# Full-precision products of a hybrid attention layer gathered into fewer groups on TensorE, and a first stage whose high part is made by ScalarE

## What was changed

The first stage:
- x comes without the core's own columns, which come later in a transfer of their own; the identity comes over ScalarE's queue, the other constants later.
- The sums of squares are products of 128 columns in four column groups; even and odd chunks are no longer added first. The counts of `keep_awake` products change.
- VectorE multiplies x by the inverse root (`normalise`) ahead of the columns of shift and scale. ScalarE makes the high part from that with scale and bias in one operation; VectorE makes h in full (`h32`) and subtracts.
- In chunks 0 and 1 the products hi by hi come first, without waiting for the low parts; then `ada`, then the two other parts.
- From chunk 2 on `columns` stands directly beside `ada`.

The loop: `native_scores` of the next even step, and `scores` of step 8, stand right behind `fox_values`, in front of the transposes and the product with V. ScalarE copies the transposed compressed probabilities (`pcT`) ahead of the exponential and the weight cut of step 1. Each `gate_add` comes one step later.

```diff
-                sp.dma_start(xT[:, k0:k1, :], d["xT"][:, k0:k1, :]).then_inc(x_in[i], 16)
-            sp.dma_start(kon[:, :], d["consts"]).then_inc(kon_in, 16)
+                sp.dma_start(xT[:, k0:k1, :], d["xT"][:, k0:k1, 0:SEQ]).then_inc(x_in[i], 16)
             for n, u in enumerate(UNITS):
                 if n >= NRAW:
                     sp.wait_ge(*released[UNITS[n - NRAW]])
...
+                if u == ("w6", 2):
+
+                    sp.wait_ge(var_done, NT)
+                    sp.dma_start(x_own[:, :, :], d["xT"][:, :, SEQ:XW]).then_inc(xo_in, 16)
                 if u == ("w6", 5):
+                    sp.dma_start(kon[:, P:K_END], d["consts"][:, P:K_END]).then_inc(kon_in, 16)
...
+            link(pool.tensor_tensor(rstd_col[:, 0:NT], ones[:, 0:NT], mhalf[:, 0:NT], ALU.pow))
...
+            act.dma_start(ident, d["consts"][:, 0:P]).then_inc(ident_in, 16)
...
             def own_high(c):
-                act.activation(h_own[:, c, :], xT[:, c, SEQ:XW], ACT.Identity, bias=shift[:, c:c + 1])\
+                act.wait_ge(xo_done, 1)
+                act.activation(h_own[:, c, :], x_own[:, c, :], ACT.Identity, bias=shift[:, c:c + 1], scale=amul[:, c:c + 1])\
                    .then_inc(own_done, 1)
 
+            act.wait_ge(xn_done, 1)
+            act.activation(rstd[:, :], RSTD_BANK[:, :], ACT.Copy).then_inc(rstd_done, 1)
             for c in range(KD):
-                if c != 1:
-                    high(c)
-                if c == 1:
+                high(c)
+                act.wait_ge(xn_done, c + 1)
+                act.wait_ge(mod_done, 2 * c + 2)
+                act.activation(h_hi[:, c, :], xT[:, c, :], ACT.Identity, bias=shift[:, c:c + 1], scale=amul[:, c:c + 1])\
+                   .then_inc(h_hi_done, 1)
+                if c == 3:
+                    act.wait_ge(xo_in, 16)
+                    act.activation(sq_odd[:, 0, :].rearrange("p (k t) -> p k t", k=KD), x_own[:, :, :], ACT.Square)\
+                       .then_inc(osq_own, 1)
+                elif c == 5:
                     act.wait_ge(rstd_ready, 2)
-                    act.activation(rstd[:, SEQ:XW], OWN_STAT[:, OWN:2 * OWN], ACT.Copy).then_inc(rstd_done, 1)
-                act.wait_ge(xm_done, c + 1)
-                act.activation(h_hi[:, c, :], xT[:, c, 0:SEQ], ACT.Identity, bias=shift[:, c:c + 1])\
-                   .then_inc(h_hi_done, 1)
-                if c == 0:
-                    act.activation(rstd[:, 0:SEQ], RSTD_BANK[:, :], ACT.Copy).then_inc(rstd_done, 1)
-
-                    act.wait_ge(x_in[XPIECE[KD - 1]], 16)
-                    act.wait_ge(sq_added, 3)
-                    act.activation(sq_even[:, 0, :].rearrange("p (k t) -> p k t", k=KD), xT[:, :, SEQ:XW], ACT.Square)\
-                       .then_inc(osq_own, 1)
-                    high(1)
-                elif c == 1:
-                    act.wait_ge(xo_done, 1)
-                    own_high(0)
-                    act.wait_ge(xo_done, 2)
-                    own_high(1)
-                else:
-                    own_high(c)
+                    act.activation(rstd_own[:, :], OWN_RSTD, ACT.Copy).then_inc(rstd_done, 1)
+                elif c >= 6:
+                    for k in range(4 * (c - 6), 4 * (c - 5)):
+                        own_high(k)
...
+                if s == 1:
+                    act.wait_ge(pcT_ready, 1)
+                    act.activation(pcT[:, :], PT_BANK[:, 0:P], ACT.Copy).then_inc(pcT_copied, 1)
...
-                if s == 1:
-                    act.wait_ge(pcT_ready, 1)
-                    act.activation(pcT[:, :], PT_BANK[:, 0:P], ACT.Copy).then_inc(pcT_copied, 1)
...
+            dve.wait_ge(ident_in, 16)
+            link(dve.tensor_reduce(ident32[:, :], ident.rearrange("p (g t) -> p t g", g=4), AX_X, ALU.add))
...
-                    dve.wait_ge(sq_summed, j - 1)
-                x_odd = xT[:, 2 * j + 1, 0:SEQ]
-                if j == KD // 2 - 1:
-                    dve.tensor_tensor(o, x_odd, x_odd, ALU.mult).then_inc(sq_added, 1)
-                else:
-                    link(dve.tensor_tensor(o, x_odd, x_odd, ALU.mult))
-                    dve.wait_ge(sq_done, j + 1)
-                    dve.tensor_tensor(o, o, sq_even[:, j % 2, :], ALU.add).then_inc(sq_added, 1)
+                    dve.wait_ge(sq_summed, 2 * j - 2)
+                x_odd = xT[:, 2 * j + 1, :]
+                dve.tensor_tensor(sq_odd[:, j % 2, :], x_odd, x_odd, ALU.mult).then_inc(odd_done, 1)
...
-            def modulate(c):
+            def normalise(c):
+                dve.wait_ge(rstd_done, 1)
+                dve.tensor_tensor(xT[:, c, :], xT[:, c, :], rstd[:, :], ALU.mult).then_inc(xn_done, 1)
+
+            def modulation(c):
                 dve.wait_ge(col_ready, c + 1)
 
                 link(dve.tensor_reduce(ada_col[:, :], MISC_BANK[:, 0:2 * P].rearrange("p (i j r) -> p i j r", i=2, j=4)[:, :, :, 0],
                                        AX_X, ALU.add))
                 dve.tensor_scalar(shift[:, c:c + 1], ada_col[:, 0:1], vecT[:, V_BSHIFT + c:V_BSHIFT + c + 1], None,
-                                  ALU.add)
-                link(dve.tensor_scalar(amul[:, c:c + 1], ada_col[:, 1:2], bscale1[:, c:c + 1],
-                                       vecT[:, V_GPRE + c:V_GPRE + c + 1], ALU.add, ALU.mult))
-                if c == 0:
-                    dve.wait_ge(rstd_ready, 1)
-                    dve.scalar_tensor_tensor(xT[:, 0, 0:SEQ], xT[:, 0, 0:SEQ], amul[:, 0:1], RSTD_BANK[:, :], ALU.mult,
-                                             ALU.mult).then_inc(xm_done, 1)
-                    return
-                w = SEQ if c == 1 else XW
-                dve.wait_ge(rstd_done, 1 if c == 1 else 2)
-                dve.scalar_tensor_tensor(xT[:, c, 0:w], xT[:, c, 0:w], amul[:, c:c + 1], rstd[:, 0:w], ALU.mult, ALU.mult)\
-                   .then_inc(xm_done, 1)
+                                  ALU.add).then_inc(mod_done, 1)
+                dve.tensor_scalar(amul[:, c:c + 1], ada_col[:, 1:2], bscale1[:, c:c + 1],
+                                  vecT[:, V_GPRE + c:V_GPRE + c + 1], ALU.add, ALU.mult).then_inc(mod_done, 1)
 
             def cut_h(c):
+                dve.wait_ge(mod_done, 2 * c + 2)
+                dve.wait_ge(xn_done, c + 1)
+                dve.tensor_scalar(h32[:, :], xT[:, c, :], amul[:, c:c + 1], shift[:, c:c + 1], ALU.mult, ALU.add).then_inc(h32_done, 1)
+                dve.wait_ge(h32_done, c + 1)
                 dve.wait_ge(h_hi_done, c + 1)
-                dve.scalar_tensor_tensor(h_lo[:, c, :], xT[:, c, 0:SEQ], shift[:, c:c + 1], h_hi[:, c, :].bitcast(F32),
-                                         ALU.add, ALU.subtract).then_inc(h_cut, 1)
-
+                dve.tensor_tensor(h_lo[:, c, :], h32[:, :], h_hi[:, c, :].bitcast(F32), ALU.subtract).then_inc(h_cut, 1)
+
+
+            dve.wait_ge(rstd_ready, 1)
+            dve.tensor_tensor(xT[:, 0, :], xT[:, 0, :], RSTD_BANK[:, :], ALU.mult).then_inc(xn_done, 1)
             ada_copy(0)
             for c in range(KD):
-                modulate(c)
+                modulation(c)
                 cut_h(c)
-                if c == 1:
-                    own_modulate(0)
-                    own_modulate(1)
                 if c + 1 < KD:
+                    normalise(c + 1)
                     ada_copy(c + 1)
-                if c == 0:
-                    own_var()
+                if c == 4:
+                    dve.wait_ge(var_ready, 2)
+                    dve.tensor_scalar(var[0:OWN, NT:NT + 1], OWN_SUM, 1.0 / DM, EPS, ALU.mult, ALU.add).then_inc(var_done, 1)
+                elif c == 5:
+                    dve.wait_ge(xo_in, 16)
+                    dve.wait_ge(osq_own, 1)
+                    dve.wait_ge(rstd_done, 2)
+                    dve.tensor_tensor(x_own[:, :, :], x_own[:, :, :], rstd_own[:, :].unsqueeze(1).to_broadcast([P, KD, OWN]),
+                                      ALU.mult).then_inc(xo_done, 1)
...
-                if s < KD:
-                    gate_add(s)
+                if 1 <= s <= KD:
+                    gate_add(s - 1)
...
+            def ada_half(c, half):
+
+                w = wait_raw(("ada", 2 * c + half))
+                for j in range(4):
+                    k = 4 * half + j
+                    last = pe.matmul(ADA_BANK[32 * j:32 * j + 32, 0:2 * P], silc[:, 0, k:k + 1].to_broadcast([P, 32]),
+                                     w[:, 256 * j:256 * j + 256], start=(half == 0), stop=(half == 1))
+                return last
+
             def ada(c):
 
-                pe.wait_ge(silc_done, 1)
-                if c:
-                    pe.wait_ge(ada_copied, c)
-                for half in range(2):
-                    w = wait_raw(("ada", 2 * c + half))
-                    for j in range(4):
-                        k = 4 * half + j
-                        last = pe.matmul(ADA_BANK[32 * j:32 * j + 32, 0:2 * P], silc[:, 0, k:k + 1].to_broadcast([P, 32]),
```

(161 more changed lines are left out.)

7 lines of the change are left out of this document (2 added, 5 removed).

## The computation

```python
# x (1, 512, 1024) float32, c (1, 1024)
shift, scale, gate = split(silu(c) @ w_ada + b_ada, 3)
h = rms_norm(x, g_pre) * (1.0 + scale) + shift
proj = h @ w_in                   # q, k, v and gates of both head groups
o_fox = fox_attention(...)        # 8 heads, forget gate added to the logits
o_nsa = nsa_attention(...)        # 8 heads over 2 key/value heads: compressed, selected, window
y = concatenate([o_fox * silu(fz), o_nsa * silu(nz)]) @ w_out
return x + gate * rms_norm(y, g_post)
```

## The kernel as it stood

| what | value |
| --- | --- |
| measured time, 3 runs | 176.46 us (175.92 to 176.56) |
| the profiled execution's own time | 177.44 us |
| its span on the slowest core (core 2) | 174.3 us; the other cores 171.7 to 173.5 us |
| mean granted TensorE clock, core 2 | 0.984; the other cores 0.995 to 1.000 |
| busy on core 2 | PE 164.4, VectorE 85.9, ScalarE 65.9, GpSimd 48.9 us |
| TensorE from 15 to 20 us | busy 3.21 of 5 us, granted clock 0.85, DMA share 1.00 |
| TensorE from 20 to 25 us | busy 4.41 of 5 us, granted clock 0.81, DMA share 1.00 |
| TensorE from 40 to 60 us | busy 20.0 of 20 us, granted clock 1.00 |
| DMA share 105 to 120, 135 to 150, 160 to 167 us | 0.33, 1.01, 0.00 |

### Its profile

The page is one execution under the profiler, slowest core; times in us unless marked ns, Lnnn a source line. Parts: engine busy times, 40 slices in busy tenths (PEclk is TensorE's granted clock), DMA queues, the critical chain, the costliest instruction groups (busy, mean ns, idle before and its releaser), DMA issues.

```text
span 174.3 us, 3086 instructions; the slowest of 8 cores (171.7 to 174.3 us)
## 1 busy us (share of the span) xinstructions
PE 164.4 (94%) x1197; PEld 119.6 (69%) x1197; DVE 85.9 (49%) x180; ACT 65.9 (38%) x138; POOL 48.9 (28%) x43
## 2 busy tenths in 40 slices
PE   6986989999999999999999999989999999999990
PEld 6951857676667787568899887767777775546660
DVE  0463323754534377998701035894692576015412
ACT  2130251333321338914332253449655332235020
POOL 3002405344134402599943050222232000000001
PEclk9999699999999999999999999999999999999997
DMA  4999999999999993499866194033853999993001
GB/s 104 244 299 305 340 348 319 344 309 348 288 317 338 329 337 141 95 294 281 295 208 192 55 334 128 0 120 125 302 135 111 284 300 287 337 354 126 0 0 62
DMA packets 13566, 39.81 MB, mean 228 GB/s; under 512 B 2032, under 2 KB 2416, under 8 KB 13552
## 3 DMA queue, kind: packets, MB, share of 16 engines
q1 hardware_dynamic: 13408, 39.57, 71.0%
q10 hardware_dynamic: 144, 0.05, 0.1%
HBM read 39.35 MB, written 0.26 MB: 227 GB/s over the span
## 4 chain that ended last, share of the span: by engine, by line
PE 57%; issue 24%; DMA 7%; DVE 5%; SPq 3%; ACT 2%; POOL 1%; POOLq 0%; DVEq 0%; ACTq 0%
PE bank L892 14%; PE bank L894 12%; PE bank L893 12%; DMA raw<-in_ada 7%; PE bank L1008 4%; PE bank L920 4%; PE bank L1051 2%; SPq L286 2%; PE bank L1186 1%; PE bank L930 1%; PE bank L907 1%; PE bank L1205 1%; PE bank L1160 1%; DVE h_lo L622 1%; ACT h_hi L394 1%
## 5 line engine op out<-in xcount | busy, mean ns | idle before, releaser
L338 POOL TENSOR_TENSOR w_lo<-raw,w_hi 128x768 fp32r<-128x768 f32 (+2 forms) x24 | 36.9, 1544 | 53.7 <-ACT w_hi L381 53.6
L892 PE MATMUL bank<-h_hi,w_hi 128*128 128x512 f32 x64 | 26.7, 417 | 0.7 <-DVE h_lo L622 0.6
L894 PE MATMUL bank<-h_hi,w_lo 128*128 128x512 f32 x64 | 25.2, 393 | 0.0
L893 PE MATMUL bank<-h_lo,w_hi 128*128 128x512 f32 x64 | 25.1, 392 | 0.0
L892 PE MATMUL bank<-w_hi,h_hi 128*128 128x264 f32 (+1 forms) x64 | 22.9, 358 | 0.0
L893 PE MATMUL bank<-w_lo,h_hi 128*128 128x264 f32 (+1 forms) x64 | 21.6, 337 | 0.0
L894 PE MATMUL bank<-w_hi,h_lo 128*128 128x264 f32 (+1 forms) x64 | 21.5, 336 | 0.0
L381 ACT ACTIVATE w_hi<-raw 128x768 fp32r<-128x768 f32 (+2 forms) x24 | 16.4, 694 | 7.6 <-DMA raw<-in_w 5.3
L892 PEld LDWEIGHTS bank<-h_hi,w_hi 128*128 128x128 f32 x64 | 12.0, 188 | 5.7 <-issue 4.0
L1008 PE MATMUL bank<-raw,h_own 128*64 128x512 f32 x64 | 15.3, 600 | 0.0
L503 ACT ACTIVATE pT<-bank 128x512 f32<-128x512 f32 x12 | 7.2, 597 | 20.2 <-PE bank L1186 20.2
(11 more groups left out here) (197 smaller groups left out, 245.7 us busy)
## 6 DMA issues: line engine op xcount, KB each, us to landing
raw<-in_ada SPq DMA_DIRECT2D x16, 512.0 KB, 12.8
raw<-in_wq SPq DMA_DIRECT2D x8, 512.0 KB, 12.0
raw<-in_gate SPq DMA_DIRECT2D x8, 512.0 KB, 3.6
raw<-in_wz SPq DMA_DIRECT2D x8, 512.0 KB, 7.3
raw<-in_wo SPq DMA_DIRECT2D x8, 512.0 KB, 9.2
raw<-in_w SPq DMA_DIRECT2D x8, 384.0 KB, 12.1
raw<-in_w2nd SPq DMA_DIRECT2D x8, 260.0 KB, 6.7
raw<-in_fv SPq DMA_DIRECT2D x8, 256.0 KB, 3.7
```

Source lines behind the costliest of these rows:

```text
L338: pool.tensor_tensor(w_lo[:, s, 0:w], raw[:, UNIT[u] % NRAW, 0:w], w_hi[:, s, 0:w].bitcast(F32), ALU.subtract).then_inc(split_done, 1)
L892: pe.matmul(dst, l_hi, r_hi, start=start, stop=False)
L893: pe.matmul(dst, l_hi, r_lo, start=False, stop=False)
L894: return pe.matmul(dst, l_lo, r_hi, start=False, stop=stop)
```

## A guess before measuring

One chain through adaLN weights, TensorE, VectorE and ScalarE was taken to bound the kernel until 23.22 us, then TensorE. Gains of 4 + 1.3 + 2 + 1 = 8.3 us, less 2 us, gave 170.2 us, 80% range 167.5 to 174.0.

## Measured

Run time went down by 0.5%.

| | before | changed | 
| --- | --- | --- |
| measured, 20 runs each | 176.18 us (175.63 to 179.12) | 175.44 us (174.73 to 176.92) |
| ratio | | 0.995, 95% interval 0.9933 to 0.9968 |
| profiled execution's own time | 177.44 us | 176.07 us |
| its slowest span | 174.3 us (core 2) | 174.3 us (core 3) |
| its spans over the cores | 171.7 to 174.3 us | 171.8 to 174.3 us |

The account below looks back on a forecast made before the run.

Parts of the forecast that it names:

- the right sign: Whole kernel: predicted faster at 170.2 us, with chances faster 0.92, within 0.5% 0.05, slower 0.03.
- The start, forecast 4 us: Start of first stage: later own columns, modulation and low part off the path, earlier root spread; first product at 19.2 us.
- Chunk 0, forecast 2.5 us: First stage: chunk 1 needs no low part at first, so 8.56 us to its first product become about 6 us.
- the 1.2 us that I charged: First stage: the moved adaLN product, in a place of its own behind chunk 1, gives back 1.2 us.
- the 1.3 us net: First stage: 2.5 us saved in chunk 0 less 1.2 us given back by the moved adaLN product.
- Fewer changes of number type, forecast 2 us: Stage and loop: fewer float32/fp32r changes, about 0.2 us each, some 5 in stage, 4 or more in loop.
- The pcT copy, forecast 1 us: Loop: copying pcT early takes about 1 us out of the stall before step 2's products.
- What I took back, 2 us: Whole kernel: 2 us deducted from the 8.3 us gain for low clock, DMA-bound end and later gate sums.
- the clock of the start: Start: TensorE does less before 17 us, so its granted clock, already 0.81, may stay low into chunk 0; within 2 us deducted.
- a DMA-bound end: End: DMA share 1.01 from 135 us, with gate sums a step later, may hold back gain; within 2 us deducted.
- The bad case I named, later gate buffers: Gate buffers freed about 4 us later delay output weights, ScalarE's own-token work holds up queries: 177.5 us; chance of slower 0.03.

## Afterwards

### Why the prediction was wrong

The change gained 0.7 us (ratio 0.995), not 6. The main cause of the miss: it took no work off TensorE. The first stage, which TensorE fills, lasts 45.1 us on every core of the kernel before, and also 45.1 us in the changed kernel once 2.1 MB of adaLN weights are left out of the transfers so that nothing comes late. The start became 1.7 us faster, and the stage gave 1.3 us of it back, 0.8 us of that in waits for those weights (means of eight cores). Even the 0.7 us are not what I had forecast: the slowest core's span is as long as before (173.65 against 173.5 us, medians over runs), and the gain lies behind it, as told below. That the forecast had the right sign is luck.

- **The start, forecast 4 us, measured 1.7** (first product at 21.9 us before and 20.2 after, mean of eight cores). Two things were wrong. I started from 23.2 us, the first product of core 2, which is the latest of the eight (20.7 to 23.2 us): 1.3 of my 4 us were this core's own delay. And I took away from the path what stood between the adaLN weights and the first product, while a second chain ran close beside it, from x over the sums of squares to the inverse root. On cores 0, 6 and 7 of the kernel before it was already the one that ended last. In the changed kernel it is on core 3: x until 11.9 us, root until 16.2, then spread, second half of the adaLN product, columns, high part, product at 20.7 us. That term was mis-sized, since a chain was shortened without asking which one would end last then.
- **Chunk 0, forecast 2.5 us, measured nothing.** I read 8.56 us from its first product to chunk 1's as 2.5 us of waiting for chunk 1's parts. The chain of waits named VectorE and ScalarE there, but TensorE's own list of waits has nothing of it, and it was busy 8.44 of 8.6 us from 23.2 us on: in that stretch it also did two adaLN products, the own-token sums and their spread. For the same reason the 1.2 us that I charged for an adaLN product behind chunk 1 was no extra. This step failed outright, and with it the 1.3 us net. The whole stage is the proof: 45.1 us before, and 45.1 us in the changed kernel where no weights come late.
- **Fewer changes of number type, forecast 2 us, measured nothing.** The first product behind a group did take 0.43 to 0.47 us, but the reason was the wrong one. A lone float32 transpose of 128 by 128 between fp32r products costs its own 0.11 us; the cost comes with a change of the tile's shape, to the 32 columns of the adaLN product and back. Half an adaLN product alone took 0.76 us and a whole one 1.20 us, so one more such group costs 2 x 0.76 - 1.20 = 0.3 us. The change leaves the number of adaLN products as it was. With adaLN product and columns joined alone the ratio was 0.9999, with the scores moved alone 1.0006; with the whole regrouping taken out of the changed kernel it was 0.9916 against 0.995, no slower. By the Trainium skill, page "TensorEngine Tiling (Array Packing)", section "Key Properties", a change of the tiling mode drains TensorE. The traces agree in that a change of shape costs time, 0.3 us for the way there and back, and show nothing of the kind for a change between float32 and fp32r.
- **The pcT copy, forecast 1 us, measured 0.6 us alone and nothing in the change.** Copy and later gate sums alone shortened the loop from 49.3 to 48.7 us on every core. In the changed kernel it lasts 49.4 us, as the moved scores no longer cover ScalarE's exponential, and TensorE waits 0.46 us there instead of 0.54 us for the copy.
- **What I took back, 2 us, had the right place for one part only.** I named the clock of the start, and that holds, though not from what I read: the 0.81 stood from 20 to 25 us on core 2 alone, where the other seven cores had 1.00. In 14 of 20 runs of the changed kernel some core ran with a mean clock under 0.985, which hardly happened before (3 cores of 552, against 19 of 160), and such a core took 173.15 us against 172.3 us for the others. Without eight filler products in the start, 56 of 64 cores did. So the mean span of all cores fell by 0.4 us (172.8 to 172.4), the slowest one's not at all (173.5 to 173.65; on a third chip the kernel before had 173.1 and 173.9). The other part, a DMA-bound end, did not appear: from the last transposes to the last product all cores take 8.4 us in both kernels.
- **What was missing: the transfers of the first stage.** They were full (share 1.00) in the kernel before and the stage did not wait for them. A start 1.7 us earlier asks for the same bytes earlier, and putting the adaLN product at the head of its chunk asks for them some 2 us earlier still. With the groups in their old places the stage is 45.5 us, with 2.1 MB less 45.1, and the same 2.1 MB taken from the kernel before change nothing (1.001).
- **The bad case I named, later gate buffers, did not come:** gate sums a step later with the early copy, alone on the kernel before, measured 0.9965, and from the first stage to the loop seven of the changed kernel's eight cores take 42.6 us, as before.

**Where the measured 0.7 us lie.** The measured time is longer than the slowest core's span, by 2.5 to 2.9 us in the kernel before (means over the runs of each chip) and 1.8 us in the changed one. This goes with the new start and its transfers and with nothing else that was changed: in all 58 runs of the five kernels that have them the difference is 1.73 to 1.96 us, also with the whole regrouping taken out, and in all 123 runs of the six kernels with the old start it is 1.98 to 3.60 us, also with the early copy and the later gate sums. What is there to see behind the span is a transfer. Before, core 2, from 174.4 to 178 us, its last instruction ending at 174.3:

```profile
DMA packets 1, 0.02 MB, mean 5 GB/s; under 512 B 0, under 2 KB 0, under 8 KB 0
q8 instruction: 1, 0.02, 2.0%
```

The changed kernel, core 3, in the same stretch:

```profile
DMA packets 0, 0.00 MB, mean 0 GB/s; under 512 B 0, under 2 KB 0, under 8 KB 0
```

It is the tenth block of 16 KB of the program's own instructions. With the old start two to five of the eight cores have it behind their last instruction, and it ends 1.9 to 3.9 us after that (on the others it comes earlier or is not in the trace); with the new start it begins at 160 to 166 us on all 40 cores of five profiles. In the six profiles with the old start the measured time is within 0.3 us of the core's end that is latest when these blocks are counted in. So the time before held a block of instructions that came too late to be of use, and the changed kernel has it earlier. That fits every profile, but no run changed it alone, and which part of the start moves it stays open.

The regrouping alone on the kernel before gained 0.7 us (0.9952) with the slowest span unchanged at 173.5 us: its difference was 2.3 us against 2.9 us in the runs beside it, so this gain too lies behind the span. The copy and gate sums alone (0.9965, 0.9926 to 1.0005) have theirs inside, slowest span 173.5 against 174.1 us in the mean, as the loop is 0.6 us shorter.

### What to carry to other kernels

Before you call a stretch of the critical chain a wait, look at what the bound engine does in it: a chain over other engines can run beside work that must be done anyway. Count what a change of order keeps constant, here the work and the number of adaLN products. Where transfers are full, an earlier start is worth only what they can deliver; place what they bring as late in its stage as its consumer allows. And when a small gain is in no core's span, look behind the last instruction before you give it to an edit.

### What the runs showed that I had not expected

- Moving an adaLN product 2 us forward in its chunk cost the changed kernel 0.9 us of stage, nearly all of it in waits for weights (46.4 against 45.5 us), and the kernel before, with time to spare, nothing (45.0 against 45.1).
- Filler products in the critical chain can pay. Without eight of them the first product came 1.3 us later, as TensorE's granted clock was 0.50 to 0.61 from 10 to 15 us on all eight cores, at or near 1.2 GHz, where seven of the changed kernel's eight had 1.00.
- VectorE's new `h32`, 0.55 us in most chunks, took 2.04 us in the first, from 19.70 us, beside GpSimd's `w_lo` of 1.81 us from 19.64 us (core 3):

```profile
19.70 2.04 DVE L614 TENSOR_SCALAR h<-xT,amul,shift 128x512 f32<-128x512 f32 x1
```

```profile
19.64 1.81 POOL L351 TENSOR_TENSOR w_lo<-raw,w_hi 128x768 fp32r<-128x768 f32 x1 [3.45 <-ACT w_hi L396]
```

The Trainium skill, page "SBUF — State Buffer", section "SBUF: two separate sides", has GpSimd share a port pair with some VectorE instructions (in a two-port mode, or with two inputs in SBUF), and whichever starts first holds it for its whole instruction. The rows fit that: `h32` ends 0.29 us behind `w_lo`, and on core 1, where no GpSimd instruction ran beside it, the first `h32` took 0.55 us. That `h32` is of that kind is not shown here.
